# Head zero's query products inside the loop over x, pool counts ahead of the first slab, norm row by halves

## The edit

The 24 products of head zero's queries are issued inside the loop over x, nine at k = 2 and three at each later k. The positions and decay parameters are loaded on the ScalarE queue behind `w_ba`, and no longer on the SyncE queue behind x. VectorE makes the pool counts and their first two reciprocals before the first slab's high part; the other two reciprocals move into head zero's levels. The norm row and the ba product are handled by halves, both key halves are evacuated and the first key tap is run before `ba` is read. The two beta products (`kd_by`, `neg_beg`) come behind head zero's queries, fewer fill products stand ahead of the preparation, and one evacuation comes later.

```diff
@@ sync
                 sp.dma_start(x_in_sb[:, k, :], x_k[k]).then_inc(x_in[k], 16)
-                if k == KT - 1:
-                    sp.dma_start(posw[:, :], pos.to_broadcast([P, WIN])).then_inc(S["pos_in"], 16)
-                    sp.dma_start(decay_par[:, 0, :], a_log.to_broadcast([P, HEADS])).then_inc(S["par_in"], 16)
-                    sp.dma_start(decay_par[:, 1, :], dt_bias.to_broadcast([P, HEADS])).then_inc(S["par_in"], 16)
@@ scalar
             act.dma_start(wba[:, :, :], w_ba).then_inc(S["ba_w_in"], 16)
+            act.dma_start(posw[:, :], pos.to_broadcast([P, WIN])).then_inc(S["pos_in"], 16)
+            act.dma_start(decay_par[:, 0, :], a_log.to_broadcast([P, HEADS])).then_inc(S["par_in"], 16)
+            act.dma_start(decay_par[:, 1, :], dt_bias.to_broadcast([P, HEADS])).then_inc(S["par_in"], 16)
...
-            act.wait_ge(S["ssum_mm"], 1)
-            act.activation(rstd_row[:, :], bank(4, 2), ACT.Ln, scale=1.0 / D, bias=eps_b[:, :])\
-                .then_inc(S["ln_x"], 1)
-            act.wait_ge(S["ln_x"], 1)
-            act.activation(rstd_row[:, :], rstd_row[:, :], ACT.Exp, scale=-0.5).then_inc(S["rstd_done"], 1)
+            for half in range(2):
+                r = rstd_row[:, halfc(half)]
+                act.wait_ge(S["ssum_mm"], half + 1)
+                act.activation(r, bank(4 + half), ACT.Ln, scale=1.0 / D, bias=eps_b[:, :]).then_inc(S["ln_x"], 1)
+                act.wait_ge(S["ln_x"], half + 1)
+                act.activation(r, r, ACT.Exp, scale=-0.5).then_inc(S["rstd_done"], 1)
@@ vector
             dve.wait_ge(S["mask_done"], 2 + LEVELS)
+            mean_counts()
+            for gp in range(2):
+                dve.reciprocal(inv_cnt[:, gp, :], inv_cnt[:, gp, :]).then_inc(S["cnt_done"], 1)
             dve.wait_ge(stage_in[0], 16)
             dve.tensor_copy(slab_hi[:, 0, :], stage[:, 0, :]).then_inc(S["slab_hi_done"], 1)
...
             first_slab_lo(2)
-            mean_counts()
-            for gp in range(2):
-                dve.reciprocal(inv_cnt[:, gp, :], inv_cnt[:, gp, :]).then_inc(S["cnt_done"], 1)
             taken = {}
-            dve.wait_ge(S["rstd_done"], 1)
-
-            dve.wait_ge(S["ba_mm"], 2)
-            dve.tensor_tensor(ba_T, bank(6, 2), rstd_row[:, :], ALU.mult).then_inc(S["ba_evac"], 1)
-            evacuate_to(1)
+            for half in range(2):
+                dve.wait_ge(S["rstd_done"], half + 1)
+
+                dve.wait_ge(S["ba_mm"], half + 1)
+                dve.tensor_tensor(ba_T[:, halfc(half)], bank(6 + half), rstd_row[:, halfc(half)], ALU.mult)\
+                   .then_inc(S["ba_evac"], 1)
+                evacuate_to(half + 1)
+            conv_taps(dve, 0, "k", taken)
             dve.wait_ge(S["ba_T_mm"], 1)
             dve.tensor_copy(ba[:, :, :], bank(6)[:, 0:8 * TT].rearrange("p (b c) -> p c b", c=8))\
                .then_inc(S["ba_done"], 1)
-            evacuate_to(2)
...
-            conv_taps(dve, 0, "k", taken)
...
                 prep(0, step)
-                if step == "sumsq_q":
-                    ...
                 evacuate_to(STARTUP_EVAC[step])
                 if step == "decay":
                     conv_taps(dve, 0, "v", taken)
-                elif step == "decay_win":
-                    for gp in range(2, PG):
-                        dve.reciprocal(inv_cnt[:, gp, :], inv_cnt[:, gp, :]).then_inc(S["cnt_done"], 1)
...
             prep(0, "queries")
+            dve.wait_ge(S["ex_done"], 1)
+            dve.wait_ge(S["beta_tabs"], 4)
+            dve.tensor_tensor(kd_by[:, :, :], beta_out[:, :, :], ex[:, 1, :, :], ALU.mult).then_inc(S["sc_dve"], 1)
+            dve.scalar_tensor_tensor(neg_beg[:, :, :], beta_in[:, :, :], -1.0, ex[:, 0, :, :], ALU.mult, ALU.mult)\
+               .then_inc(S["sc_dve"], 1)
             evacuate_to(PASS_END[0])
...
+                        if step == "level5c" and h == 0:
+                            for gp in range(2, PG):
+                                dve.reciprocal(inv_cnt[:, gp, :], inv_cnt[:, gp, :]).then_inc(S["cnt_done"], 1)
@@ tensor (dense() now stands ahead of this loop, otherwise as it was)
                 else:
                     pe.wait_ge(S["x_lo"], k + 1)
                     first_products(k)
+                if k > 1:
+
+                    dense(9 if k == 2 else 3, INDEX["q", 0, 0] + 1)
                 if k % 4 == 3:
                     ba_products(k)
...
-BA_AT, STARTUP_FIRST = 33, 51
+BA_AT, STARTUP_FIRST = 14, 30
...
-STARTUP_EVAC = {"sumsq_k": FIRST + 1, "decay": FIRST + 2, "decay_win": FIRST + 2, "kk": FIRST + 2, "sumsq_q": FIRST + 2}
+STARTUP_EVAC = {"sumsq_k": FIRST + 1, "decay": FIRST + 1, "decay_win": FIRST + 1, "kk": FIRST + 1, "sumsq_q": FIRST + 1}
```

More of the change, by code:

```diff
@@ L901, in _, with mean_counts @@
         def _(dve):
+            def mean_counts():
+                dve.wait_ge(S["pos_in"], 16)
+                dve.tensor_scalar(live[:, :], posw[:, 0:LEAD], 0.0, None, ALU.is_ge)
+                for gp, w in enumerate(POOL_WINDOWS):
+                    dve.tensor_scalar(inv_cnt[:, gp, :], posw[:, :], 1.0, float(w), ALU.add, ALU.min)\
+                       .then_inc(S["cnt_done"], 1)
+                dve.wait_ge(S["cnt_done"], PG)
+                for gp in range(PG):
+                    dve.tensor_scalar(inv_cnt[:, gp, :], inv_cnt[:, gp, :], 1.0, None, ALU.max)\
+                       .then_inc(S["consts_done"], 1)
+                dve.wait_ge(S["consts_done"], 3 + PG)
+                dve.wait_ge(S["cols_in"], 16)
+                dve.tensor_tensor(pool_bias[:, :], cols[:, COL_POOL_B:COL_POOL_B + PG],
+                                  cols[:, COL_POOL_S:COL_POOL_S + PG], ALU.mult).then_inc(S["cnt_done"], 1)
             dve.memset(eps_b[:, :], EPS).then_inc(S["eps_done"], 1)
@@ L934, in first_slab_lo @@
                    .then_inc(S["slab_lo_done"], 1)
[L936 to L949, removed]
             def add_square(k):
@@ L1342, in ba_products, with dense @@
                         last.then_inc(S["ba_mm"], 1)
+            at = [INDEX["q", 0, 0], 0]
+            def dense(n, until):
+                for _ in range(n):
+                    g, u = at
+                    if g >= until:
+                        return
+                    slab, kind, i, half = GROUPS[g]
+                    if u == 0:
+                        if g >= FIRST:
+                            pe.wait_ge(S["dense_evac"], g - 1 if g > FIRST + 1 else g - FIRST + 1)
+                        if slab in SPLIT_SLABS:
+                            pe.wait_ge(S["slab_lo_done"], SPLIT_SLABS.index(slab) + 1)
+                        else:
+                            pe.wait_ge(S["xwn_done"], 1)
+                            pe.wait_ge(stage_in[slab % 2], 16 * (slab // 2 + 1))
+                    if slab in SPLIT_SLABS:
+                        k, part = divmod(u, 3)
+                        m = SPLIT_SLABS.index(slab)
+                        w = (slab_hi, slab_lo, slab_hi)[part][:, m % 2, blk(k)]
+                        a = (xw_hi, xw_hi, xw_lo)[part]
+                        if kind in "kv":
+                            dst, a = bank(dense_bank(g)), a[:, k, halfc(half)]
+                        else:
+                            dst, a = bank(dense_bank(g))[:, 0:PROJ], a[:, k, R0:SEQ]
+                    else:
+                        dst, w, a = bank(dense_bank(g))[:, 0:PROJ], stage[:, slab % 2, blk(u)], xwn[:, u, :]
+                    last = pe.matmul(dst, w, a, start=(u == 0), stop=(u == UNITS[g] - 1))
+                    at[1] += 1
+                    if at[1] == UNITS[g]:
+                        last.then_inc(S["dense_done"], 1)
+                        at[:] = [g + 1, 0]
             for k in range(KT):
@@ L1361, in _ @@
             for half in range(2):
-                last = pe.matmul(bank(4 + half), ones[:, :], rstd_row[:, halfc(half)], start=True, stop=True)
-            last.then_inc(S["ssum_mm"], 1)
+                pe.matmul(bank(4 + half), ones[:, :], rstd_row[:, halfc(half)], start=True, stop=True)\
+                    .then_inc(S["ssum_mm"], 1)
             def transpose_inverses(h, lv):
@@ L1421, in inverse_of @@
                 return (fin_lhs, fin[:, 0, :])[b % 2][:, blk(b // 2)]
[L1423 to L1456, removed]
             def prep(h, step):
@@ L1483, in prep @@
                     else:
-                        pe.wait_ge(S["ln_x"], 1)
-                        pe.wait_ge(S["ba_evac"], 1)
+                        pe.wait_ge(S["ln_x"], 2)
+                        pe.wait_ge(S["ba_evac"], 2)
                     for half in range(2):
```

## The program it belongs to

```python
h = rmsnorm(x, norm1_w)
proj = h @ w_in                                   # q, k, v, z, b, a, and the pooling columns
qkv = silu(causal_dwconv(qkv_raw, conv_w))        # short conv, 4 taps
q = l2norm(q) * DN_HEAD_DIM ** -0.5; k = l2norm(k)
beta = sigmoid(b_raw); g = -exp(a_log) * softplus(a_raw + dt_bias)
o_a = rmsnorm(chunk_gated_delta_rule(q, k, v, g, beta), onorm_w) * silu(z)   # 4 heads, chunks of 64
for gi, win in enumerate((2, 4, 8, 16)):          # pooling groups
    cnt = minimum(pos, win)                       # pos = 1, 2, ...
    pooled = (c - lagged) / cnt - ug              # c: cumulative sum
o_b = (pooled @ pool_w + pool_b) * pool_scale
x = x + concatenate([o_a, o_b]) @ w_out
h = rmsnorm(x, norm2_w)
gate, val = split(causal_dwconv(h @ w_up, ffn_conv_w) + ffn_conv_b)
x = x + (silu(gate) * val) @ w_down
y = rmsnorm(x, final_norm_w)
```

## Where the time went without the edit

| what | value |
|---|---|
| measured time | 414.92 us (414.64 to 417.51) |
| time of the profiled execution | 415.64 us |
| its span, slowest core | 413.9 us |
| PE busy | 377.2 us (91%) |
| DVE busy | 239.3 us (58%) |
| ACT busy | 178.3 us (43%) |
| POOL busy | 133.0 us (32%) |
| chain that ended last | PE 75%, DVE 14%, issue 4%, ACT 3%, DMA 3% |
| positions on the SyncE queue | 15.1 us from issue to landing |
| w_ba on the ScalarE queue | 8.3 us from issue to landing |

### One profiled run, no edit

The page is one execution under the profiler, slowest core; times in us unless marked ns, Lnnn a source line. Parts: engine busy times, 40 slices in busy tenths (PEclk is TensorE's granted clock), DMA queues, the critical chain, the costliest instruction groups (busy, mean ns, idle before and its releaser), DMA issues.

```text
span 413.9 us, 7386 instructions; the slowest of 8 cores (402.7 to 413.9 us)
## 1 busy us (share of the span) xinstructions
PE 377.2 (91%) x2914; PEld 322.9 (78%) x2914; DVE 239.3 (58%) x521; ACT 178.3 (43%) x326; POOL 133.0 (32%) x133
## 2 busy tenths in 40 slices
PE   0799998999999997999798989979999999999994
PEld 0556877777677885877687868979999999999992
DVE  5998997937876687475845545324433333332333
ACT  3873475544615534054233044026444334434444
POOL 9313234724264053200110420003533443344340
PEclk9999999999999999699959999899888888888888
DMA  7931101009300220000975595201988877787001
GB/s 200 321 135 53 51 2 40 13 2 273 135 2 2 72 81 0 2 2 28 265 216 140 190 303 163 76 0 55 300 288 279 297 257 256 265 295 278 28 0 51
DMA packets 13170, 56.02 MB, mean 135 GB/s; under 512 B 1744, under 2 KB 3024, under 8 KB 10064
## 3 DMA queue, kind: packets, MB, share of 16 engines
q1 hardware_dynamic: 12848, 55.40, 40.9%
q10 hardware_dynamic: 288, 0.16, 0.3%
HBM read 55.03 MB, written 0.52 MB: 134 GB/s over the span
## 4 chain that ended last, share of the span: by engine, by line
PE 75%; DVE 14%; issue 4%; ACT 3%; DMA 3%; SPq 0%; DVEq 0%; ACTq 0%
PE ps L1752 22%; PE ps L1452 20%; PE ps L1568 4%; PE ps L1730 3%; DMA big<-in_xT 3%; PE ps L1732 3%; PE ps L1734 3%; DVE rstd_row L955 2%; PE ps L1526 2%; PE ps L1390 2%; PE ps L1538 2%; PE ps L1469 2%; PE ps L1378 2%; PE ps L1410 1%; PE ps L1507 1%
## 5 line engine op out<-in xcount | busy, mean ns | idle before, releaser
L1752 PEld LDWEIGHTS ps<-kv,ring 128*128 128x128 f32 x704 | 95.2, 216 | 1.7
L1752 PE MATMUL ps<-kv,ring 128*128 128x130 f32 x704 | 95.2, 301 | 0.0
L609 POOL TENSOR_TENSOR slab_lo<-ring,slab_hi 128x1024 fp32r<-128x1024 f32 x22 | 51.9, 2359 | 107.9 <-ACT slab_hi L862 107.9
L1294 DVE SCALAR_TENSOR_TENSOR raw<-ps,cols,raw 128x128 f32<-128x128 f32 x88 | 30.9, 351 | 70.8 <-ACT raw L872 69.1
L1452 PE MATMUL ps<-xw_hi,slab_hi 128*128 128x512 f32 (+1 forms) x120 | 48.7, 406 | 0.0
L1452 PE MATMUL ps<-xw_hi,slab_lo 128*128 128x512 f32 (+1 forms) x120 | 48.2, 402 | 0.0
L1452 PE MATMUL ps<-xw_lo,slab_hi 128*128 128x512 f32 (+1 forms) x120 | 47.0, 392 | 0.0
L872 ACT ACTIVATE raw<-ps,cols 128x128 f32<-128x128 f32 x44 | 20.2, 458 | 51.7 <-PE ps L1752 51.7
L776 ACT ACTIVATE t<-ps 128x256 f32<-128x256 f32 x24 | 9.4, 391 | 59.0 <-PE ps L1378 58.9
L1452 PE MATMUL ps<-xwn,stage 128*128 128x146 f32 x176 | 28.1, 307 | 3.8 <-DVE z_all L1003 3.3
L516 POOL TENSOR_TENSOR slab_lo<-stage,slab_hi 128x256 fp32r<-128x256 f32 x24 | 21.8, 938 | 25.2 <-ACT slab_hi L625 25.2
(11 more groups left out here) (307 smaller groups left out, 713.8 us busy)
## 6 DMA issues: line engine op xcount, KB each, us to landing
ring<-in_w_up SPq DMA_DIRECT2D x22, 1024.0 KB, 7.2
ring<-in_w_down SPq DMA_DIRECT2D x22, 512.0 KB, 8.2
stage<-in_w_in SPq DMA_DIRECT2D x20, 512.0 KB, 5.0
big<-in_xT SPq DMA_DIRECT2D x8, 512.0 KB, 12.1
big<-in_w_out SPq DMA_DIRECT2D x1, 2560.0 KB, 14.4
big<-in_w_out SPq DMA_DIRECT2D x1, 1024.0 KB, 5.6
xwn<-in_xT SPq DMA_DIRECT2D x1, 520.0 KB, 7.9
big<-in_w_out SPq DMA_DIRECT2D x1, 512.0 KB, 6.2
```

The lines of the kernel that those rows point to most:

```text
L609: pool_.tensor_tensor(down_lo[:, g % 2, :], ring_down(g), down_hi[:, g % 2, :].bitcast(F32), ALU.subtract)\
L1294: dve.scalar_tensor_tensor(y, bank(up_bank(g, e))[:, LEAD - tap:WIN - tap], cols[:, c + LEAD - tap:c + LEAD - tap + 1], y, ALU.mult, ALU.add)\
L1752: last = pe.matmul(bank(up_bank(g, e))[:, 0:WIN], ring_up(g)[:, e, k, :], h2[:, k, :], start=(k == 0), stop=(k == KT - 1))
```

## A guess before measuring

VectorE was taken to bound the start until 33.3 us, then gapless TensorE up to head zero's first transposes. 414.9 - 4.0 + 3.2 + 1.0 = 415.1 us, range 412.3 to 417.6.

## Timing with the edit

Slower: a run takes 2.8% more time than it did.

The changed kernel took 428.46 us (median of four runs, 425.75 to 428.87) where the kernel before took 414.88 us: a ratio of 1.0279, 95% interval 1.0212 to 1.0347. It is slower by 12 to 14 us (the ratio gives 11.6, the medians 13.6), outside the range forecast.

The account below looks back on a forecast made before the run.

Parts of the forecast that it names:

- The forecast counted nothing for VectorE's chain ahead of the keys' sum, as TensorE's fill hid it.: Ahead of the keys' norm: norm by halves and earlier taps shorten a VectorE chain already hidden by TensorE's fill; nothing counted.
- Four products left behind the first transposes cover 1.0 us.: Behind head zero's first transposes: about four remaining key products cover TensorE's 1.16 us wait for VectorE; 1.0 us gained.
- The counts wait for the positions and cost about 3.2 us.: Before the first slab's high part: counts begin likely at 10 to 11.5 us; about 3.2 us lost at the loop's end.
- strongest way to clearly slower: At the x loop: positions land at 12 us or later, the whole loop slips 5 us, nothing caught up; 418 us.
- The query products are nearly free inside the loop over x, 3.0 us won.: Head zero's 24 query products leave TensorE's gapless stretch for the x loop, whose gaps make them cheap; 3.0 us gained.
- VectorE's late work costs about 1 us.: Behind the first transposes: VectorE, pacing head zero's first levels, gets one more evacuation and two beta products; about 1 us lost.

## Looking back

### Why the prediction was wrong

The forecast was no change: 4.0 us won, 3.2 us lost to a late start and 1.0 us to extra work of VectorE behind head zero's first transposes. The changed kernel was slower by a factor of 1.0279. The main cause is the shortened fill, the key and value products that keep TensorE busy while VectorE and ScalarE prepare head zero. The change took 16 of 60 such products away from ahead of the keys' sum of squares, and what that sum waits for on VectorE did not come sooner by as much. TensorE sat idle for 4.28 us, and on the profiled core the clock then granted was 0.50 for 5.3 us. With these 16 products put back alone, the keys' sum started at the same time (58.03 for 57.99 us), the idle time was 0.58 us, head one's first transposes started at 116.14 instead of 124.45 us, 8.3 us earlier, of 14.5 us lost by then, and the ratio to the kernel before fell from 1.0279 to 1.0143. The second cause is the pool counts, moved to where they wait for their input: put back alone they brought head one 5.4 us forward and the ratio to 1.0168. The intervals of these two ratios overlap (1.0116 to 1.0170 and 1.0128 to 1.0208), so that the fill is the larger part rests on the starts in the traces.

Point by point:

- **The forecast counted nothing for VectorE's chain ahead of the keys' sum, as TensorE's fill hid it.** This is the step that failed. It held with the old fill and was carried over to a shorter one. The forecast counted four of the products taken away as cover behind the transposes and never set VectorE's ready time against TensorE's new arrival. In the old trace both could be read: the keys' square ended at 51.4 us and the evacuation of the fourth group of products near 53.3, and TensorE came at 53.54, so the slack was some 0.2 us. In the changed kernel TensorE came 14.0 us behind the start of the norm's matmuls instead of 20.2, 6.2 us sooner: 16 key and value products (3.7 us) and the 24 query products (3.0 us) no longer stood between. VectorE ended that evacuation 18.2 us behind the same point instead of 20.0, only 1.9 us sooner. The difference less the old slack is 4.1 us, and the stall was 4.28 us.
- **Four products left behind the first transposes cover 1.0 us.** They did shorten the wait ahead of level one, from 1.16 to 0.23 us. But head zero's levels then took 46.30 us, against 43.64 with the products back in front. The products are themselves in the stretch, and a second stall, 1.78 us long, was followed by a clock of 0.51. That second drop was seen together with the shortened fill; it was not isolated.
- **The counts wait for the positions and cost about 3.2 us.** The mechanism was right and the term too small. The positions landed at 12.5 us, not 10 to 11.5, so the case that the forecast named as its strongest way to clearly slower, a landing at 12 us or later, is what came. By the forecast's own terms that case gives 414.9 - 4.0 + 5.0 + 1.0 = 416.9 us and not the 418 it was given, and even so it holds no stall. VectorE's first low part began 6.7 us late, its last sum of squares ended 5.0 us late, so it caught up 1.7 us (1.3 forecast), and TensorE started the norm's matmuls 6.7 us late. With the counts put back alone these came 4.8 us earlier, and head one 5.4 us. With the positions merely issued first they came 2.8 us earlier.
- **The query products are nearly free inside the loop over x, 3.0 us won.** Half right. In the changed kernel VectorE finished its last sum at 38.25, and TensorE only came to the norm at 39.76: from the second block on it had no gap left, and until 25.6 us its products ran at 0.43 us each. So 1.5 us of the 3.0 were given back there. With counts and fill both put back the norm's matmuls still started 2.5 us later than before the change (35.45 for 32.98). Of this VectorE's own last sum accounts for some 1.7 us (34.6 for 32.9 on the median core), with some 0.8 us left for TensorE's longer list.
- **The loads moved to ScalarE's queue cost x nothing.** The forecast had no term for this. With counts and fill both put back, ScalarE could start on the third block of x only at 16.28 instead of 14.27 us, with waits for x to land. That the moved loads, which now share the time with x, are the reason is likely; no run moved them alone, so it is not shown.
- **VectorE's late work costs about 1 us.** Right in kind, 1.6 us in size: head zero's levels took 43.64 us with it and 42.08 without, at the same fill. The forecast had left out the two reciprocals moved into them.

The lost time by undoing parts, at head one's transposes: the fill 8.3 us, the counts 5.4 us, both together 11.8 us of 14.5. They do not simply add, because with the counts back VectorE comes later to the evacuation that the products of `ba` wait for: with both put back TensorE idled there for up to 1.40 us, and on four cores the clock fell to about 0.50 behind it. From the norm's matmuls to the keys' sum that kernel took 19.3 us, where the 20.2 of the kernel before less 3.0 us of query products would be 17.2. Not all of the 14.5 us comes through to the end, where the kernel is 12 to 14 us slower. With VectorE's late work undone too the time was 401.09 us, beside 399.0 to 402.6 for the kernel before. The moved query products, halves and early tap, taken together with the moved loads, bring no gain in time that could be measured.

### What to carry to other kernels

When filler is taken from ahead of a wait, read when the other engine is ready and when the filling engine will now arrive. The filler can only go once the wait's last releaser moves by as much, and that releaser need not be the chain that was made faster: here it was an evacuation behind four taps of another tensor. Every product moved ahead of the stretch shortens the fill too, and not only those that are moved behind it. Price a stall of TensorE with the clock that follows it. Work moved into an idle gap of an in-order engine brings its inputs with it, so check their landing time under the load of that moment and not on a quiet queue.

### What the runs showed of the hardware

A stall of TensorE cost more than half as much again in clock. In the changed kernel, after 4.28 us of idle time, the granted clock was 0.50 for 5.3 us, and the 3.75 us for the keys' sum had been 1.91; at half the pace these 5.3 us held some 2.7 us of extra time, an estimate from the two clocks. The drop came after shorter idle times too. After 1.78 us, with TensorE busy for only 0.64 of the 2.7 us that end with it, the clock was 0.51. With the counts put back one core that idled 2.10 us ran the same sum in 3.10 us, while another that idled 2.25 us ran it in 1.96. With counts and fill both put back one core had 0.50 behind the small products of `ba` after 1.38 us of idle time ahead of them, and another the same after 0.24 us, while a third with 1.21 us kept 1.00. With the fill alone put back it stayed at 1.00 after 0.57 us and after 1.19 us. The length of the idle time by itself does not tell these cases apart.

A load of 65 KB issued at 1.73 us needed 10.7 us to land while x was being loaded, from a queue that held only 156 KB ahead of it. Issued first on that queue it needed 6.2 to 7.3 us on the eight cores.

The late start of head one in the changed kernel is the same whether the MLP runs at a granted clock of 0.81, as in the cores read of its first trace, or of 1.00, as in its second: the median start of head one's transposes was 124.45 and 124.26 us.
